# HGRN scores of a decoder trunk: a predicated copy in place of a masked product and an addition

## The chip, the core and the metric

The kernel runs on one core of a Trainium2 chip. The metric is device time in microseconds, from one launch that computes the whole step. Engines are called as in the profile: PE (TensorE matmuls) and PEld (its weight loads), DVE (VectorE), ACT (ScalarE), POOL (GpSimd) and SP (SyncE, which only issues transfers here). SBUF is the on-chip memory of 128 partitions, and a bank is one of the eight parts of PSUM, 512 float32 columns each, into which PE writes.

## What is computed

One layer of a decoder trunk for a prompt of 512 tokens and 8 samples of 8 tokens (576 rows of 1024 features, float32): a mixer block of four parallel branches, a cross attention into 256 memory tokens, and a mixture of 16 experts. The change lies in the fourth branch of the mixer, HGRN2, a gated linear recurrence with 4 heads of 128 keys and 128 values:

```
bcum = jnp.cumsum(lfc, axis=1)
diff = bcum[:, :, None] - bcum[:, None, :]
decay = jnp.exp(jnp.where(mask, diff, -jnp.inf))
att = jnp.einsum('bthk,bshk,btshk->bhts', qc, kc, decay)
o_intra = jnp.einsum('bhts,bshv->bthv', att, vc)
```

`lfc` is the logarithm of the forget gate of each token and key, `mask` lets token t see tokens s up to t. `att` holds the scores of a head; they weight the values. Everything else of the branch (the state carried from chunk to chunk, the norm, the output gate) is not touched.

## The kernel before

Everything is one function, `trunk`, which writes each engine's program out by hand, with semaphores between them. Work of the mixer is a list of steps made by `mixer_steps`, and every engine walks through the same list and does its own part of each step. The steps of HGRN are spread among those of the input projection ("z" steps, long runs of matmuls on the 576 rows, whose weights are split by POOL into a rounded part and a rest, L2456 and L2458), so that PE has projection work while the other engines prepare HGRN's operands. PE takes its steps strictly in this order.

Each of the four heads h has the steps prep, keys, state, diag, lev0 to lev8, out, norm. The scores of a head are held in the SBUF tile `att`, 128 partitions (s) by 576 columns: four blocks of 128x128 for the prompt (columns 0 to 511) and one of 64x64 for the samples. Since the decay between s and t cannot be written as one product over the whole block, it is done by levels: LEVELS is 64, 32, 16, 8, 4, 2, 1, and level l computes those pairs (s, t) that lie in the two halves of one span of twice the level's size. The pairs of different levels are disjoint, and with the diagonal they fill the triangle. Masks of zeros and ones for each level lie in the constants tile `cst`, from column C_MASK on, 128 columns per level. The levels of size 4 and less also have a block for the samples.

For each level, in this order of dependence:
- DVE subtracts cumulated logs (L1887 and L1888, both operands in SBUF), into `tmp`.
- ACT takes the exponential (L903).
- DVE scales the queries (L1901) and the keys (L1902), both operands in SBUF. L1902 raises the semaphore hg_x.
- PE waits for hg_x and multiplies keys by queries, four blocks of 128x128 into a bank named L{h}{l}, and a 64x64 block into a second bank M{h}{l} for small levels (`level`, all matmuls through the helper's line L1181).
- DVE multiplies the bank by the level's mask into the SBUF tile `att_m` (L1911), releases the bank, and adds `att_m` to `att` (L1916).

The diagonal (L1871) writes `att` first, in the step diag, so that it holds zeros off the diagonal. The levels are shifted against each other: in step lev{n}, DVE subtracts for level n, scales for level n-1, and adds the scores of level n-2. After the last addition of a head the semaphore hg_att is raised; PE's step out waits for it and multiplies the values by `att`. The step norm ends the head (ACT, then DVE).

`released(name)` waits until the bank's reader has finished, `arrived` until PE has filled it, and `link` makes the engine wait for its own last instruction. The tile `att_m` is also used in the step state (L1849) as an operand of a matmul.

Of the kernel before, what the change touches and what calls it, by code (L numbers as in the profile page):

```python
# [9 lines left out]
I32 = mybir.dt.int32  # L10
ALU = mybir.AluOpType
# [10 lines left out]
P = 128  # L22
# [335 lines left out]
def trunk(nc, x_p, x_s, mem, ck, cv, st_conv, st_h, st_pool, st_hg, ln_in_g, ln_in_b, w_in, b_in, sgu_g, sgu_b_ln,  # L358
# [20 lines left out]
    with ExitStack() as ctx:  # L379
# [7 lines left out]
        def sem(name):  # L387
            return ctx.enter_context(nc.semaphore(name))
# [175 lines left out]
        def arrived(eng, name):  # L564
# [16 lines left out]
        biased = sem("token_major_biased")  # L581
        hg_ln, hg_b, hg_e, hg_d, hg_k, hg_kd = (sem("hgrn_log"), sem("hgrn_cumulated"), sem("hgrn_decay"),
                                                sem("hgrn_tail_log"), sem("hgrn_tail"), sem("hgrn_keys"))
        hg_vm, hg_sub, hg_exp, hg_x, hg_att, hg_rs, hg_done = (
            sem("hgrn_values_masked"), sem("hgrn_level_log"), sem("hgrn_level_decay"), sem("hgrn_level_scaled"),
            sem("hgrn_scores"), sem("hgrn_rms"), sem("hgrn_head_done"))
        hg_stored = sem("hgrn_states_stored")
        pl_pad, pl_d = sem("pool_padded"), sem("pool_differences")
        lr_c0, lr_y, lr_u, lr_l = sem("lru_abs"), sem("lru_exp"), sem("lru_one_plus"), sem("lru_ln")
# [587 lines left out]
        def _(pe):  # L1177
# [110 lines left out]
            def hgrn(what, h):  # L1288
# [23 lines left out]
                elif what == "diag":  # L1312
                    pe.wait_ge(hg_ln, h + 1)
                    for half in range(2):
                        released(f"q{h}_{half}")
                    level(f"L{h}d", f"M{h}d", tmp[:, 3], q_all[:, h])
                elif what.startswith("lev"):
                    n = int(what[3:]) - 1
                    if 0 <= n < len(LEVELS):
                        pe.wait_ge(hg_x, len(LEVELS) * h + n + 1)  # L1320
                        x = tmp[:, 2 if n % 2 == 0 else 5]
                        level(f"L{h}{n}", f"M{h}{n}" if LEVELS[n] <= 4 else None, x, x)
                elif what == "out":
                    pe.wait_ge(hg_att, h + 1)
                    released(f"U{h}")
                    qe = f_all[:, h]
                    ps, fu = acquire(pe, f"OP{h}")
                    for c in range(4):
                        o = ps[:, P * c:P * c + P]
                        m = mm(o, i_tok[:, c, hc], att[:, P * c:P * c + P], True, c == 0)  # L1330
                        if c:
                            m = mm(o, s_pr[:, c - 1, :], qe[:, P * c:P * c + P], False, True)
                    m.then_inc(fu, 1)
                    pe.wait_ge(s0_landed, 16 * (h + 1))
                    ps, fu = acquire(pe, f"OS{h}")
                    mm(ps[:, 0:TS], i_tok[0:TS, 4, hc], att[0:TS, TP:T], True, False)
                    for b in range(NSEQ):
                        m = mm(ps[:, LSEQ * b:LSEQ * b + LSEQ], s_old[:, b, :], qe[:, TP + LSEQ * b:TP + LSEQ * b + LSEQ],
                               False, b == NSEQ - 1)
                    m.then_inc(fu, 1)  # L1340
                elif what == "norm":
                    released(f"OP{h}")
                    released(f"OS{h}")
                    ones = cst[:, C_ONE:C_ONE + P]
                    ps, fu = acquire(pe, f"SP{h}")
                    mm(ps[:, :], ones, tmp[:, 4, 0:TP], True, True).then_inc(fu, 1)
                    ps, fu = acquire(pe, f"SS{h}")
                    mm(ps[:, 0:TS], ones, tmp[:, 4, TP:T], True, True).then_inc(fu, 1)
# [389 lines left out]
        def _(dve):  # L1738
            seen = [0]

            def link(ins):

                seen[0] += 1
                ins.then_inc(dve_step, 1)
                dve.wait_ge(dve_step, seen[0])
# [65 lines left out]
            def cview(col, rows, shape):  # L1811

                return cst[0:rows, col:col + shape[1]].unsqueeze(1).to_broadcast([rows, shape[0], shape[1]])

            def hgrn(what, h):
# [58 lines left out]
                elif what.startswith("lev"):  # L1874
# [28 lines left out]
                    if n >= 2:  # L1903
                        l = n - 2
                        parts = [(f"L{h}{l}", 0, TP, (4, P), P)]
                        if LEVELS[l] <= 4:
                            parts.append((f"M{h}{l}", TP, T, (1, TS), TS))
                        for name, a, z, shape, rows in parts:
                            ps, fr = arrived(dve, name)
                            o = att_m[0:rows, a:z]  # L1910
                            dve.tensor_tensor(o.rearrange("p (a c) -> p a c", c=shape[1]),  # L1911
                                              ps[0:rows, 0:z - a].rearrange("p (a c) -> p a c", c=shape[1]),
                                              cview(C_MASK + P * l, rows, shape), ALU.mult).then_inc(fr, 1)
                            released(name)
                            s = att[0:rows, a:z]
                            ins = dve.tensor_tensor(s, s, o, ALU.add)  # L1916
                            if l == len(LEVELS) - 1 and a:
                                ins.then_inc(hg_att, 1)
                            else:
                                link(ins)  # L1920
                elif what == "norm":
                    dve.wait_ge(hg_rs, h + 1)
                    for half in range(2):
# [792 lines left out]
```

## Time and profile before

| | us |
|---|---|
| median of 3 runs | 1447.47 |
| lowest, highest | 1446.07, 1449.24 |
| span of the profiled execution, first to last instruction | 1444.2 |
| PE busy in it | 1313.3 |
| DVE busy in it | 810.9 |
| ACT busy in it | 557.8 |
| POOL busy in it | 461.2 |

Times in the rows further down are counted from the start of the profiled span. A group of instructions is given as line, engine, operation, output and inputs, with the busy time, the mean duration of one in ns, and the idle time of the engine in front of them. In a timeline each row is a start, a duration and an instruction, with the idle time in front of it and what ended it in brackets; an instruction's duration contains the time that it stood still after its start.

### The profile page before, as it was taken

How to read it: one execution, taken by the hardware profiler on the slowest of the kernel's cores; microseconds unless marked ns; L12 is line 12 of the kernel's file. 1: busy time of each engine (PE TensorE's matmuls, PEld its weight loads, DVE VectorE, ACT ScalarE, POOL GpSimd, SP SyncE). 2: the span in 40 equal slices, each digit the busy share in tenths (PEclk: the TensorE clock that was granted, in tenths of full speed). 3: DMA queues.
4: the chain of work that ended last, by engine and by line, in shares of the span. 5: the costliest groups of instructions: out<-in, count | busy, mean ns of one | idle time of the engine just before them, and what ended most of it. 6: DMA issues, size and time to landing. Idle time of an engine off the chain costs nothing.

```text
span 1444.2 us, 20949 instructions
## 1 busy us (share of the span) xinstructions
PE 1313.3 (91%) x8333; PEld 1174.6 (81%) x8333; DVE 810.9 (56%) x1075; ACT 557.8 (39%) x779; POOL 461.2 (32%) x329
## 2 busy tenths in 40 slices
PE   4997998989999897999999999987994999999985
PEld 4997998989888786889999889874993788888872
DVE  7138275483725677732232253133547799999866
ACT  1343421525320454410000001244214787888853
POOL 8465655554335332223333501501001000000042
PEclk9998999999999999999999999999895999999997
DMA  7453323332212221223434600628316899999973
GB/s 245 153 205 104 110 83 104 109 97 74 61 55 85 87 67 44 66 74 102 120 103 133 192 0 1 219 75 320 141 69 228 309 401 411 411 411 413 409 261 96
DMA packets 154958, 240.00 MB, mean 166 GB/s; under 512 B 7728, under 2 KB 112361, under 8 KB 146545
## 3 DMA queue, kind: packets, MB, share of 16 engines
q1 hardware_dynamic: 131616, 177.98, 35.2%
q0 software_dynamic: 15856, 51.53, 10.1%
q10 hardware_dynamic: 7393, 9.20, 1.8%
q8 instruction: 65, 1.06, 0.3%
q14 instruction: 28, 0.23, 0.0%
HBM read 218.80 MB, written 24.60 MB: 169 GB/s over the span
## 4 chain that ended last, share of the span: by engine, by line
PE 48%; ACT 3%; DVE 3%; issue 1%; DMA 1%; POOL 0%; DVEq 0%; POOLq 0%; ACTq 0%
PE bank L1181 46%; ACT kv_t L792 1%; PE bank L1646 1%; DMA kv_v<-in_cache_mem_v_dram 1%; PE bank L1206 0%; PE bank L1654 0%; PE bank L1509 0%; ACT pT L792 0%; ACT hs L1163 0%; DVE x_tok L1768 0%; DMA xg<-x_scratch,table 0%; DMA yb<-expert_rows,ints 0%; ACT hs L1159 0%; POOL ya L2638 0%; DVE x_tok L2401 0%
## 5 line engine op out<-in xcount | busy, mean ns | idle before, releaser
L2148 DVE TENSOR_TENSOR expert_weights_lo<-expert_weights,expert_weights_hi 128x2048 fp32r<-128x2048 f32 x96 | 218.4, 2290 | 34.7 <-ACT expert_weights_hi L1072 33.5
L1072 ACT ACTIVATE expert_weights_hi<-expert_weights 128x2048 fp32r<-128x2048 f32 x96 | 182.7, 1916 | 13.8 <-PE bank L1181 13.7
L1181 PE MATMUL bank<-x_hi,gate_weights_hi 128*128 128x288 f32 x512 | 164.1, 321 | 12.1 <-ACT gate L951 11.5
L1181 PE MATMUL bank<-x_lo,gate_weights_hi 128*128 128x288 f32 x512 | 152.6, 298 | 0.0
L1181 PE MATMUL bank<-x_hi,gate_weights_lo 128*128 128x288 f32 x512 | 152.5, 298 | 0.0
L1181 PE MATMUL bank<-x_hi,mixer_weights_hi 128*128 128x288 f32 x448 | 138.4, 309 | 0.9 <-ACT q_all L832 0.9
L1181 PE MATMUL bank<-x_lo,mixer_weights_hi 128*128 128x288 f32 x448 | 135.1, 301 | 0.0
L1181 PE MATMUL bank<-x_hi,mixer_weights_lo 128*128 128x288 f32 x448 | 134.8, 301 | 0.0
L1181 PE MATMUL bank<-ob,branch_weights 128*128 128x288 f32 (+1 forms) x512 | 134.5, 405 | 0.0
L2458 POOL TENSOR_TENSOR mixer_weights_lo<-mixer_weights,mixer_weights_hi 128x1024 fp32r<-128x1024 f32 x52 | 128.2, 2466 | 4.2
L951 ACT ACTIVATE gate<-bank,pc 128x288 f32<-128x288 f32 x64 | 31.9, 501 | 227.5 <-PE bank L1181 224.8
L2456 POOL CAST mixer_weights_hi<-mixer_weights 128x1024 fp32r<-128x1024 f32 x52 | 60.1, 1156 | 179.8 <-PE bank L1181 149.8
L1181 PEld LDWEIGHTS bank<-x_hi,gate_weights_hi 128*128 128x128 f32 x512 | 98.0, 191 | 16.8 <-issue 14.1
L1181 PEld LDWEIGHTS bank<-ob,branch_weights 128*128 128x128 f32 x512 | 93.4, 189 | 20.3
L2515 POOL CAST gate_weights_hi<-gate_weights 128x1024 fp32r<-128x1024 f32 x32 | 34.5, 1078 | 234.5 <-DMA gate_weights<-in_w_in_dram 234.5
L1181 PE MATMUL bank<-expert_weights_hi,xgT_hi 128*128 128x512 f32 x256 | 102.5, 400 | 4.7 <-DVE xgT_lo L2349 4.7
L2088 DVE TENSOR_TENSOR prod<-gate,bank 128x288 f32<-128x288 f32 x48 | 21.8, 454 | 142.0 <-PE bank L1181 124.3
L1181 PE MATMUL bank<-expert_weights_hi,xgT_lo 128*128 128x512 f32 x256 | 100.9, 394 | 0.0
L1181 PE MATMUL bank<-expert_weights_lo,xgT_hi 128*128 128x512 f32 x256 | 100.7, 393 | 0.0
L1181 PEld LDWEIGHTS bank<-x_lo,gate_weights_hi 128*128 128x128 f32 x512 | 98.0, 191 | 2.5
L2623 POOL DMA_INDIRECT xg<-x_scratch,table x16 | 23.8, 1490 | 232.5 <-PE bank L1646 211.2
L1181 PEld LDWEIGHTS bank<-x_hi,gate_weights_lo 128*128 128x128 f32 x512 | 97.8, 191 | 0.0
(450 smaller groups left out, 3251.8 us busy)
## 6 DMA issues: line engine op xcount, KB each, us to landing
expert_weights<-in_e_wg_dram SPq DMA_DIRECT2D x32, 1024.0 KB, 9.4
expert_weights<-in_e_wu_dram SPq DMA_DIRECT2D x32, 1024.0 KB, 10.2
expert_weights<-in_e_wd_dram SPq DMA_DIRECT2D x32, 1024.0 KB, 10.0
mixer_weights<-in_w_in_dram SPq DMA_DIRECT2D x36, 512.0 KB, 4.1
gate_weights<-in_w_in_dram SPq DMA_DIRECT2D x32, 512.0 KB, 4.0
branch_weights<-in_w_branch_dram SPq DMA_DIRECT2D x32, 256.0 KB, 3.7
kv_k<-in_cache_mem_k_dram POOLq DMA_DIRECT2D x8, 1024.0 KB, 7.4
kv_v<-in_cache_mem_v_dram POOLq DMA_DIRECT2D x8, 1024.0 KB, 6.0
```

What stands on the lines that cost most here:

```text
L792: act.activation(dst, ps[0:rows, cols[0]:cols[1]] if len(dst.shape) == 2 else ps[0:rows, cols[0]:cols[1]].rearrange("p (a b) -> p a b", a= ...
L951: act.activation(gate[:, b, :], bank[b][:, 0:HALF], ACT.Sigmoid, bias=pc[:, bass.ds(col, 1)]).then_inc(free[b], 1)
L1072: act.activation(w_hi[n % HIS][:], w_raw[n % RAW][:], ACT.Copy).then_inc(w_hi_done, 1)
L1181: return pe.matmul(out, lhsT, rhs, start=start, stop=stop)
L1646: m = pe.transpose(ps[:, P * e:P * e + P], xg[:, u, c:D:KD], ident)
L2088: dve.tensor_tensor(prod[:, half, :], gate[:, half, :], bank[nb][:, 0:HALF], ALU.mult).then_inc(free[nb], 1)
L2148: dve.tensor_tensor(w_lo[n % RAW][:], w_raw[n % RAW][:], w_hi[n % HIS][:].bitcast(F32), ALU.subtract).then_inc(w_lo_done, 1)
L2456: pool.tensor_copy(z_hi_of(n)[:], z_raw[n % Z_RAW][:]).then_inc(z_hi_done, 1)
L2458: pool.tensor_tensor(z_lo[n % Z_RAW][:], z_raw[n % Z_RAW][:], z_hi_of(n)[:].bitcast(F32), ALU.subtract).then_inc(z_lo_done, 1)
L2515: pool.tensor_copy(g_hi[d % 2][:], g_raw[d % 2][:]).then_inc(g_hi_done, 1)
L2623: return pool.indirect_dma_start(xg[:, u, :], None, x2_d, bass.IndirectOffsetOnAxis(ap=table[:, t:t + 1], axis=0))
```

## The change

The masked product into `att_m` and the addition to `att` become one predicated copy: where the level's mask, read as an integer, is not zero, the bank's value is written into `att`; elsewhere `att` keeps what it has. The bank is released by this copy. The semaphore hg_att goes, and PE's step out waits for the release of the last level's two banks instead.

```diff
-        hg_vm, hg_sub, hg_exp, hg_x, hg_att, hg_rs, hg_done = (
+        hg_vm, hg_sub, hg_exp, hg_x, hg_rs, hg_done = (
             sem("hgrn_values_masked"), sem("hgrn_level_log"), sem("hgrn_level_decay"), sem("hgrn_level_scaled"),
-            sem("hgrn_scores"), sem("hgrn_rms"), sem("hgrn_head_done"))
+            sem("hgrn_rms"), sem("hgrn_head_done"))
...
                 elif what == "out":
-                    pe.wait_ge(hg_att, h + 1)
+                    released(f"L{h}{len(LEVELS) - 1}")
+                    released(f"M{h}{len(LEVELS) - 1}")
                     released(f"U{h}")
...
                         for name, a, z, shape, rows in parts:
                             ps, fr = arrived(dve, name)
-                            o = att_m[0:rows, a:z]
-                            dve.tensor_tensor(o.rearrange("p (a c) -> p a c", c=shape[1]),
-                                              ps[0:rows, 0:z - a].rearrange("p (a c) -> p a c", c=shape[1]),
-                                              cview(C_MASK + P * l, rows, shape), ALU.mult).then_inc(fr, 1)
+                            dve.copy_predicated(att[0:rows, a:z].rearrange("p (a c) -> p a c", c=shape[1]),
+                                                cview(C_MASK + P * l, rows, shape).bitcast(I32),
+                                                ps[0:rows, 0:z - a].rearrange("p (a c) -> p a c", c=shape[1])).then_inc(fr, 1)
                             released(name)
-                            s = att[0:rows, a:z]
-                            ins = dve.tensor_tensor(s, s, o, ALU.add)
-                            if l == len(LEVELS) - 1 and a:
-                                ins.then_inc(hg_att, 1)
-                            else:
-                                link(ins)
```

## Rows read from the trace of the kernel before

**Rows 1.** The page: busy us of each engine, share of the span, instructions.

```profile
PE 1313.3 (91%) x8333; PEld 1174.6 (81%) x8333; DVE 810.9 (56%) x1075; ACT 557.8 (39%) x779; POOL 461.2 (32%) x329
```

**Rows 2.** DVE's groups: two by tile (ns min/median/max, first and last start), four by form.

```profile
L1911 DVE TENSOR_TENSOR att_m<-bank,cst x40: 216/685/694, 117.9 to 402.3; 128x512 f32<-128x512 f32 x28, 64x64 f32<-64x64 f32 x12
L1916 DVE TENSOR_TENSOR att<-att,att_m x40: 216/692/2553, 118.7 to 402.5; 128x512 f32<-128x512 f32 x28, 64x64 f32<-64x64 f32 x12
...
L1916 DVE TENSOR_TENSOR att<-att,att_m 128x512 f32<-128x512 f32 x28 | 34.6, 1237 | 1.0
L1911 DVE TENSOR_TENSOR att_m<-bank,cst 128x512 f32<-128x512 f32 x28 | 19.3, 688 | 24.5 <-PE bank L1181 24.4
L2019 DVE RECIPROCAL tmp<-tmp 128x576 f32<-128x576 f32 x4 | 15.0, 3754 | 0.1
L2182 DVE COPY oT<-bank 128x512 f32<-128x512 f32 x8 | 5.5, 692 | 18.5 <-PE bank L1181 18.5
```

**Rows 3.** PE's waits from 80 to 440 us: us in total, times, longest.

```profile
PE bank L1181 <- DVE tmp L1902: 20.0, 7, 4.9
PE bank L1181 <- DVE att L1916: 0.7, 1, 0.7
```

**Rows 4.** Timeline of PE: the matmuls behind these waits.

```profile
137.87 2.36 PE L1181 MATMUL bank<-tmp 128*128 128x128 f32 x10 [3.76 <-DVE tmp L1902]
...
204.50 1.16 PE L1181 MATMUL bank<-tmp 128*128 128x128 f32 x8 [1.27 <-DVE tmp L1902]
224.23 2.48 PE L1181 MATMUL bank<-tmp 128*128 128x128 f32 x10 [3.78 <-DVE tmp L1902]
244.01 0.71 PE L1181 MATMUL bank<-att,i_tok 128*128 128x128 f32 x4 [0.72 <-DVE att L1916]
308.50 1.91 PE L1181 MATMUL bank<-tmp 128*128 128x128 f32 x8 [4.86 <-DVE tmp L1902]
385.94 1.16 PE L1181 MATMUL bank<-tmp 128*128 128x128 f32 x8 [1.63 <-DVE tmp L1902]
```

**Rows 5.** Timeline of DVE in front of the wait at 137.87.

```profile
130.10 0.69 DVE L1911 TENSOR_TENSOR att_m<-bank,cst 128x512 f32<-128x512 f32 x1 [1.84 <-PE bank L1181]
130.82 2.54 DVE L1916 TENSOR_TENSOR att<-att,att_m 128x512 f32<-128x512 f32 x1
133.39 1.18 DVE L1887 TENSOR_TENSOR tmp<-tmp 128x288 f32<-128x288 f32 x1
134.49 2.59 DVE L1888 TENSOR_TENSOR tmp<-tmp 128x288 f32<-128x288 f32 x1
...
137.37 0.45 DVE L1902 TENSOR_TENSOR tmp<-tmp 128x288 f32<-128x288 f32 x1
```

**Rows 6.** Timeline of POOL in the same stretch.

```profile
130.42 2.39 POOL L2458 TENSOR_TENSOR mixer_weights_lo<-mixer_weights,mixer_weights_hi 128x1024 fp32r<-128x1024 f32 x1
132.76 1.50 POOL L2456 CAST mixer_weights_hi<-mixer_weights 128x1024 fp32r<-128x1024 f32 x1
134.34 2.43 POOL L2458 TENSOR_TENSOR mixer_weights_lo<-mixer_weights,mixer_weights_hi 128x1024 fp32r<-128x1024 f32 x1
```

**Rows 7.** Timeline of DVE in front of the wait at 308.50.

```profile
300.31 1.22 DVE L1916 TENSOR_TENSOR att<-att,att_m 128x512 f32<-128x512 f32 x1
...
303.97 1.65 DVE L1888 TENSOR_TENSOR tmp<-tmp 128x256 f32<-128x256 f32 x1
305.55 2.56 DVE L1901 TENSOR_TENSOR tmp<-q_all,tmp 128x256 f32<-128x256 f32 x1
```

**Rows 8.** Timeline of POOL in front of the wait at 308.50.

```profile
304.28 1.05 POOL L2456 CAST mixer_weights_hi<-mixer_weights 128x1024 fp32r<-128x1024 f32 x1
305.42 2.41 POOL L2458 TENSOR_TENSOR mixer_weights_lo<-mixer_weights,mixer_weights_hi 128x1024 fp32r<-128x1024 f32 x1
```

**Rows 9.** Windows: busy us of PE, PEld, DVE, ACT, POOL; PE's granted clock; DMA.

```profile
138.00:140.00 2.00, 2.00 (x10) 1.78 (x10) 1.93 (x5) 0.28 (x1) 0.00 (x0) 0.51 0.88 259
...
224.00:226.00 2.00, 1.77 (x8) 1.77 (x8) 1.93 (x5) 0.65 (x2) 0.00 (x0) 0.50 0.72 213
```

## The prediction

> **What bounds the kernel now.** Three views were read in this order. The page's busy shares come first: PE is busy for 91% of the span [rows 1], so the kernel as a whole is a queue of matmuls, and an operation on DVE matters only where PE stands still for it. The changed lines run from 117.9 to 402.5 us [rows 2], the stretch in which PE works through the input projection and takes the HGRN steps in between. The second view is the list of what PE waited for there [rows 3]: 20.0 us in seven waits for DVE's L1902, the product that hands a level's scaled keys to PE, and 0.7 us once for the addition L1916 itself, in front of the head's output. PE waits there for nothing else that the change touches, and 20.7 us is therefore all that can be had directly. The third view is the timeline of PE, DVE and POOL around each of these waits [rows 4 to 8]. It shows whether the removed addition lies in the chain that ends at the wait.
>
> **What the change removes.** In each head (four of them), seven levels have a 128x512 product (L1911) and an addition (L1916), and three also a 64x64 pair: 28 large and 12 small additions go. The large ones took 34.6 us in all, a mean of 1237 ns, while their products took 688 ns [rows 2]. The median addition is 692 ns and the longest 2553 ns; the longest product is 694 ns [rows 2]. So some additions stand still in the middle. The timeline tells why: the addition at 130.82 lasts 2.54 us while POOL splits mixer weights from 130.42 on for 2.39 us, and it ends just behind POOL's operation [rows 5, 6]. The additions read att and att_m, both in SBUF; the products read a bank and one SBUF mask and never stand still.
>
> **What it adds.** A predicated copy of the same 128x512, data from the bank, mask from SBUF. The trace of before has none. The nearest row is the product, 688 ns, which streams the same two operands and writes as many elements. From below, even DVE's plain copy of a 128x512 bank takes 692 ns [rows 2], so a predicate will not make it faster. From above, the pair it replaces is 0.69 + 0.03 + 0.69 = 1.41 us unstalled, and the slowest elementwise row is the reciprocal, 3754 ns for 576 columns [rows 2], 6.5 ns a column, which would make the copy 3.34 us. I take 0.69 us, by the product, which is nearest. The release of the bank moves with the copy, as it did with the product. PE's output step waits on two bank semaphores instead of one counter; the second is raised by the same DVE queue a moment after the first, so I cost it at nothing.
>
> **Where the chain gets shorter.** A DVE step is: subtractions of level n, scaling of level n-1, scores of level n-2. So in each head the scaling of levels 0 and 1 comes before any addition of that head. Three of the seven waits are of these levels (one is shown, 204.50, 1.27 us [rows 4]); with the four below subtracted from 20.0 they are 5.97 us, and the change leaves them alone. The other waits:
>
> 137.87 (3.76 us idle) and 224.23 (3.78) [rows 4] are level 4 of heads 0 and 1, with one pattern. At 130.10 DVE gets level 2's result from PE (a time PE sets), multiplies, adds until 133.36, subtracts twice (the second for 2.59 us), scales twice, and PE starts [rows 5]. POOL runs three operations against it: 130.42 for 2.39, 132.76 for 1.50, 134.34 for 2.43 us [rows 6]. Each of them holds up one DVE operation with two SBUF inputs: the addition, then the first subtraction, then the second. Without the addition the first subtraction starts at 130.82 and meets the same POOL operation, the second meets the next, and the scaling L1901 meets the third, which ends at about 136.55, some 0.2 us earlier because POOL too is held less. L1901 then ends near 136.87, L1902 at 137.24, PE starts at 137.29 in place of 137.87. The addition's 2.54 us are inherited by the operation behind it; only one short operation and POOL's 0.2 us come back: 0.58 us. By the same pattern the wait in head 1 gives 0.60.
>
> 308.50 (4.86) [rows 4] is level 2 of head 2. The addition at 300.31 took 1.22, L1901 stood 2.56 us from 305.55 on, until POOL's operation of 305.42 was over [rows 7, 8]. Moved up by one place, L1901 meets POOL's cast at 304.28 (1.05 us) and L1902 the operation of 305.42 (2.41 us), which ends at 307.83 [rows 8]; L1902 ends near 308.1, and 0.34 us come back. If L1901 slips in ahead of that cast, L1902 meets the cast instead and about 2.7 us come back.
>
> 385.94 (1.63) [rows 4] is level 2 of head 3, where POOL is idle: one clean addition with its hand-over, 0.69 + 0.03 = 0.72 us. 244.01 (0.72) [rows 4] is the output of head 1, which waited for the last additions; with a copy of 0.69 and 0.22 us in their place the result is there more than 2 us earlier, and the 0.72 us go.
>
> All other additions have cover: DVE waited 24.4 us for PE's level results [rows 2], so there a shorter step only waits longer. If that cover went, each would be worth 0.72 us.
>
> Sum: 0.58 + 0.60 + 0.34 + 0.72 + 0.72 = **2.96 us**. The Trainium skill (SBUF — State Buffer, Who interferes with whom) says that a DVE instruction with two SBUF inputs and a GpSimd instruction that reads SBUF exclude each other for a whole instruction, while one with a single SBUF input is left alone; the longest product and the longest addition here, 694 and 2553 ns [rows 2], agree, and by it the copy, with its data in a bank, does not stall. The same rule is what speaks against a large gain: an exclusive turn is handed on, and were the stall the addition's own, the sum would be 7.8 us.
>
> **The clock.** After 138 us and after 224 us PE runs at the lower of its two levels, 1.2 GHz (0.51 and 0.50 granted [rows 9]), and does half the work for a while behind the wait. The waits of this pattern stay 3.2 us long, so I expect the falls to stay and to cost what they cost: 0 in the sum. A spell that is 3 us longer or shorter is worth 1.5 us either way, which goes into the range.
>
> **From span to time.** The profiled span is 1444.2 us, 3.3 us under the median of 1447.47, and the page does not say how much of that is start and end and how much is the run. The same 3.3 us are put on the new span: 1444.2 - 3.0 = 1441.2, and with it **1444.5 us**. About 0.2% of this time, 2.9 us, is what a measurement can tell from no change, so the forecast lies just at that border, which is at 1444.6. PE's later work follows its own queue, and DVE, ACT, POOL and the weight loads behind it are released by PE, so I let the gain pass to the end whole.
>
> **Rivals.**
> - The stall goes with the addition: 2.57 + 2.58 + 1.25 + 0.72 + 0.72 = 7.8 us, 1439.7, and up to 4.5 us less if two waits get so short that the clock stays up. Against it: in the rows each POOL operation finds a DVE operation to hold up. 0.12.
> - L1901 slips ahead of the cast at 304.28: 2.96 + 2.4 = 5.3 us, 1442.1. For it: POOL computes nothing just before that cast. Against it: the second subtraction started in the same gap, at 303.97, and stood 1.65 us [rows 7]. 0.10.
> - The copy stalls as the addition did (it reads its destination, or the mask through the path that POOL also uses): the first two waits and the third give nothing, 1.44 us remain, 1446.0. Against it: the product reads the same operands. 0.13.
> - The time is given back: PE comes sooner to a wait whose end has not moved, half of the gain stays, 1446.0. Against it: what PE waits for later starts from PE's own results. 0.10.
> - Slower: the predicated copy runs at several cycles a column. Above 1.41 us it costs more than the pair. At the reciprocal's 6.5 ns a column it is 3.34 us, 1.93 us more in each of seven levels, 13.5 us a head, of which the 24.4 / 4 = 6.1 us that DVE waits for PE absorb a part; four heads cost 30 us, 1477. Against it: no row of a bank-reading DVE operation with two operands is that slow. 0.05, of which 0.01 stays under the border.
>
> **How the numbers follow.** The forecast has 0.50, with a range of its own from 1443.0 to 1446.0 (the clock's 1.5 us on both sides); a little over half of it, 0.28, lies below the border. Faster by over 0.2%: 0.28 + 0.12 + 0.10 = 0.50. Slower: 0.04. Within: 0.46. The range from 1440.5 to 1446.8 leaves out most of the first rival, the slow copy and the edges, about 2 in 10.
>
> **What would show it.** The copy's row: 28 of about 690 ns with no long ones. The 40 additions are gone, and with them 34.6 us of large ones, but DVE's busy time falls by less, since the operations behind them inherit stalls: the means of L1887, L1888 and L1901 rise. PE's wait for the scaling falls from 20.0 to about 18 us, the one of 0.7 us for the output is gone. Wrong would be: waits of levels 4 that fall by 2.5 us (the stall was not handed on), a copy with rows of over 2 us beside POOL, a copy over 1.41 us, or waits that shrink as said while the span does not.

## The result: 1445.5 us before, 1436.7 us after

| | before | after |
|---|---|---|
| median, us (20 runs of before, 19 of after) | 1445.46 | 1436.70 |
| ratio with its 95% interval | | 0.9939 [0.9926, 0.9952] |
| the profiled execution, time / span, us | 1446.07 / 1444.2 | 1436.27 / 1434.5 |
| PE's waits for the keys' scaling, 80 to 440 us | 20.0 | 15.1 |
| PE's wait for the scores | 0.7 | none |

The change makes the kernel some 8.8 us faster. The forecast was 1444.5 us, in a range of 1440.5 to 1446.8. The sign was right; the size was wrong by a factor of three. A twentieth run of the changed kernel, 2194.55 us at a mean granted clock of 0.557, was a slow one and is left out.

The page of the changed kernel, beside [rows 1]: busy us, share of the span, instructions.

```profile
PE 1310.5 (91%) x8333; PEld 1171.5 (82%) x8333; DVE 784.0 (55%) x1035; ACT 557.8 (39%) x779; POOL 461.7 (32%) x329
```

DVE's groups, beside [rows 2]: the copy by tile (ns least, median, longest), then three groups by form from 80 to 440 us. These lines of the code are one higher than before: L1888 and L1889 subtract, L1902 and L1903 scale. POOL's cast and split are L2450 and L2452 here.

```profile
L1911 DVE COPY_PREDICATED att<-cst,bank x40: 220/730/753, 118.1 to 391.0; 128x512 f32<-128x512 int32 x28, 64x64 f32<-64x64 int32 x12
...
L1911 DVE COPY_PREDICATED att<-cst,bank 128x512 f32<-128x512 int32 x28 | 20.7, 738 | 38.9 <-PE bank L1181 38.9
L1888 DVE TENSOR_TENSOR tmp<-tmp 128x288 f32<-128x288 f32 x12 | 14.1, 1178 | 0.4
...
L1902 DVE TENSOR_TENSOR tmp<-q_all,tmp 128x288 f32<-128x288 f32 x12 | 11.3, 940 | 0.1
```

The same two operations in the kernel before, in the same view:

```profile
L1887 DVE TENSOR_TENSOR tmp<-tmp 128x288 f32<-128x288 f32 x12 | 6.9, 579 | 0.4
L1901 DVE TENSOR_TENSOR tmp<-q_all,tmp 128x288 f32<-128x288 f32 x12 | 5.5, 455 | 0.1
```

The copy costs 738 ns, and its longest, 753 ns, shows that it never stood still. The 34.6 us of large additions are gone [rows 2], but DVE's busy time fell by 26.9 us only. Most of what is missing is in the operations behind the copy: the subtractions and scalings of all heads took 78.1 us in place of 69.7. The first subtraction of 288 columns rose from a mean of 579 to 1178 ns, the first scaling from 455 to 940 ns. They inherited the stalls. The second subtraction did not, though the prediction named it too: its mean over both forms fell from 659 to 599 ns.

Timeline of PE in the changed kernel: the matmuls behind its waits, beside [rows 4] (start, duration, instruction, idle time in front).

```profile
137.46 1.77 PE L1181 MATMUL bank<-tmp 128*128 128x128 f32 x10 [3.17 <-DVE tmp L1903]
204.02 1.16 PE L1181 MATMUL bank<-tmp 128*128 128x128 f32 x8 [1.27 <-DVE tmp L1903]
223.15 1.06 PE L1181 MATMUL bank<-tmp 128*128 128x128 f32 x5 [3.18 <-DVE tmp L1903]
...
302.18 1.16 PE L1181 MATMUL bank<-tmp 128*128 128x128 f32 x8 [1.76 <-DVE tmp L1903]
...
375.81 0.38 PE L1181 MATMUL bank<-tmp 128*128 128x128 f32 x1 [0.95 <-DVE tmp L1903]
```

| wait of PE | before | after | gain | forecast |
|---|---|---|---|---|
| head 0, level 4 | 3.76 | 3.17 | 0.59 | 0.58 |
| head 1, level 4 | 3.78 | 3.18 | 0.60 | 0.60 |
| head 1, output | 0.72 | none | 0.72 | 0.72 |
| head 2, level 2 | 4.86 | 1.76 | 3.10 | 0.34 |
| head 3, level 2 | 1.63 | 0.95 | 0.68 | 0.72 |
| sum | | | 5.69 | 2.96 |

Four of the five terms came out to within 0.04 us, and the wait of 1.27 us that belongs to a first level did not move. DVE and POOL in front of the wait at 137.46 show the turn that is handed on, beside [rows 5, 6].

```profile
130.27 0.73 DVE L1911 COPY_PREDICATED att<-cst,bank 128x512 f32<-128x512 int32 x1 [2.57 <-PE bank L1181]
131.04 2.26 DVE L1888 TENSOR_TENSOR tmp<-tmp 128x288 f32<-128x288 f32 x1
133.22 1.29 DVE L1889 TENSOR_TENSOR tmp<-tmp 128x288 f32<-128x288 f32 x1
134.44 2.60 DVE L1902 TENSOR_TENSOR tmp<-q_all,tmp 128x288 f32<-128x288 f32 x1
136.96 0.44 DVE L1903 TENSOR_TENSOR tmp<-tmp 128x288 f32<-128x288 f32 x1
```

```profile
130.60 2.39 POOL L2452 TENSOR_TENSOR mixer_weights_lo<-mixer_weights,mixer_weights_hi 128x1024 fp32r<-128x1024 f32 x1
132.94 1.26 POOL L2450 CAST mixer_weights_hi<-mixer_weights 128x1024 fp32r<-128x1024 f32 x1
134.28 2.44 POOL L2452 TENSOR_TENSOR mixer_weights_lo<-mixer_weights,mixer_weights_hi 128x1024 fp32r<-128x1024 f32 x1
```

POOL's three operations still hold up three of DVE's: the first subtraction, the second, and the first scaling, each one place further on than before.

The second part of the gain lies behind the waits, in PE's clock. Windows of PE, first of before, then of after: length, busy time with its instructions, granted clock (1.00 is 2.4 GHz, 0.50 is 1.2 GHz), DMA share and GB/s.

```profile
228.00:230.00 2.00, 2.00 (x10) 0.50 0.00 0
309.00:311.00 2.00, 2.00 (x11) 0.50 0.87 256
336.00:338.00 2.00, 2.00 (x10) 0.50 0.00 0
```

```profile
228.00:230.00 2.00, 2.00 (x18) 1.00 0.00 0
309.00:311.00 2.00, 2.00 (x18) 1.00 0.00 0
336.00:338.00 2.00, 2.00 (x17) 1.00 0.68 180
```

In each of these windows PE is busy throughout, and at the upper level it issues 17 or 18 matmuls where it issued 10 or 11. Added up as (1 - granted clock) over windows of one microsecond from 100 to 430 us, the lower level cost 15.4 us before and 10.2 us after. A spell at the lower level cost 1.7 us, or 3.4 us: seven spells before, two of them of 3.4 us, and five after, one of them of 3.4 us.

### The profile page after: what moved, and what is told of

The parts are those of the page before. It is cut to its first block, busy times and chain, and to the rows that moved or that the text cites. A ratio compares the mean times of both kernels' runs of the same rounds, so it can differ in the third digit from the quotient of the medians.

```text
span 1434.5 us, 20917 instructions
## 1 busy us (share of the span) xinstructions
PE 1310.5 (91%) x8333; PEld 1171.5 (82%) x8333; DVE 784.0 (55%) x1035; ACT 557.8 (39%) x779; POOL 461.7 (32%) x329
## 3 DMA queue, kind: packets, MB, share of 16 engines
q0 software_dynamic: 15856, 51.53, 10.1%
## 4 chain that ended last, share of the span: by engine, by line
PE 48%; ACT 3%; DVE 3%; issue 1%; DMA 1%; POOL 0%; DVEq 0%; POOLq 0%; ACTq 0%
PE bank L1181 46%; ACT kv_t L792 1%; PE bank L1647 1%; DMA kv_v<-in_cache_mem_v_dram 1%; PE bank L1206 0%; PE bank L1655 0%; PE bank L1510 0%; ACT pT L792 0%; DMA xg<-x_scratch,table 0%; ACT hs L1163 0%; DVE x_tok L1769 0%; DMA yb<-expert_rows,ints 0%; POOL ya L2632 0%; ACT hs L1159 0%; DVE x_tok L2395 0%
## 5 line engine op out<-in xcount | busy, mean ns | idle before, releaser
L2452 POOL TENSOR_TENSOR mixer_weights_lo<-mixer_weights,mixer_weights_hi 128x1024 fp32r<-128x1024 f32 x52 | 128.1, 2463 | 4.2
L2450 POOL CAST mixer_weights_hi<-mixer_weights 128x1024 fp32r<-128x1024 f32 x52 | 59.7, 1147 | 170.3 <-PE bank L1181 140.6
L2509 POOL CAST gate_weights_hi<-gate_weights 128x1024 fp32r<-128x1024 f32 x32 | 34.6, 1082 | 234.5 <-DMA gate_weights<-in_w_in_dram 234.5
## 6 DMA issues: line engine op xcount, KB each, us to landing
expert_weights<-in_e_wu_dram SPq DMA_DIRECT2D x32, 1024.0 KB, 10.2
```

The costliest lines, as they stand in the source:

```text
L2450: pool.tensor_copy(z_hi_of(n)[:], z_raw[n % Z_RAW][:]).then_inc(z_hi_done, 1)
L2452: pool.tensor_tensor(z_lo[n % Z_RAW][:], z_raw[n % Z_RAW][:], z_hi_of(n)[:].bitcast(F32), ALU.subtract).then_inc(z_lo_done, 1)
L2509: pool.tensor_copy(g_hi[d % 2][:], g_raw[d % 2][:]).then_inc(g_hi_done, 1)
```

## Two sums over all runs

Each run lists its span and its mean granted clock. Their product, N, is roughly the span that PE would have had at 2.4 GHz throughout, and the rest, C, is what the lower level cost. N counts waits and work; C counts the clock. The split is rough, since a low clock over an idle PE is counted in C too. The 41 runs of before were taken in three groups beside the experiments, whose means of N lie between 1382.4 and 1383.7 us and those of C between 59.7 and 61.9; a difference of about 1 us between two kernels is not told by this table. Means in us, with the standard error where there are several runs:

| kernel | runs | time | N | C |
|---|---|---|---|---|
| before | 41 | 1445.5 | 1383.3 ± 0.2 | 60.2 ± 0.4 |
| after | 19 | 1436.3 | 1378.8 ± 0.3 | 55.6 ± 0.7 |
| pair again in one place | 12 | 1441.4 | 1379.8 ± 0.4 | 59.7 ± 0.4 |
| copy in that place alone | 12 | 1444.3 | 1383.2 ± 0.4 | 59.3 ± 1.1 |
| before, three waits filled | 6 | 1437.9 | 1383.3 ± 0.5 | 52.7 ± 0.9 |
| after, large copies twice | 6 | 1439.1 | 1379.9 ± 0.7 | 57.0 ± 1.4 |
| after, three waits filled | 4 | 1433.7 | 1378.1 ± 1.1 | 53.7 ± 1.0 |
| scores one step later, copy | 5 | 1423.6 | 1369.4 ± 0.5 | 52.3 ± 0.9 |
| scores one step later, pair | 6 | 1439.5 | 1377.9 ± 0.6 | 59.7 ± 0.9 |
| scores one step later, copy, one wait filled | 4 | 1419.0 | 1370.4 ± 0.3 | 46.8 ± 1.6 |

From before to after N falls by 4.6 us and C by 4.6 us: by this split half of the gain is shorter waits and half is clock. The forecast had 2.96 and 0.

## The experiments

The theory from the rows so far: the waits shrink as in the table, head 2 by the slip of its scaling ahead of POOL's cast, and shorter waits keep the clock up. The rivals: head 2's gain has nothing to do with the copy there, or the clock's part is a chance of the one profile.

**The pair again in one place.** The changed kernel with product and addition in head 2's first level.

```diff
+                            if (h, l) == (2, 0):
+                                o = att_m[0:rows, a:z]
+                                dve.tensor_tensor(o..., ps..., cview(C_MASK + P * l, rows, shape), ALU.mult).then_inc(fr, 1)
+                                released(name)
+                                s = att[0:rows, a:z]
+                                link(dve.tensor_tensor(s, s, o, ALU.add))
+                                continue
```

> The changed kernel with the product and addition put back in one place of 28: head 2, level 0 (result exact). Theory A (one place and the clock): of the 9.7 us between the two traces, 3.1 us are the wait of PE in front of head 2's level 2 (4.86 to 1.76 us), because one scaling got its turn ahead of POOL's cast, and about 1.8 us the half-rate stretch that followed it. Then this kernel has that wait back at 4.5 to 4.9 us and is about 5 us slower than the changed one: some 4 us under the kernel before. Theory B (spread evenly): each of the 28 places brings about a 28th of the gain, and the clock goes its own way: 0.3 us slower than the changed kernel, the wait stays under 2.5 us.

Measured: 1441.33 us, 0.9975 [0.9961, 0.9988] of before. PE's matmul behind the wait in head 2, and two windows of PE:

```profile
307.96 2.08 PE L1181 MATMUL bank<-tmp 128*128 128x128 f32 x8 [4.93 <-DVE tmp L1903]
...
309.00:311.00 2.00, 2.00 (x10) 0.50 0.76 221
336.00:338.00 2.00, 2.00 (x10) 0.50 0.00 0
```

The wait is back at 4.93 us, and with it the half clock at 309 and at 336 us. This one place of 40 is worth 5.1 us of the 9.2 in the table of means: 1.0 ± 0.5 of N and 4.1 ± 0.8 of C.

**The copy in that place alone.** The mirror image: the kernel before, with the copy in head 2's first level only.

```diff
+                            if (h, l) == (2, 0):
+                                dve.copy_predicated(att[0:rows, a:z]..., cview(C_MASK + P * l, rows, shape).bitcast(I32), ps...).then_inc(fr, 1)
+                                released(name)
+                                continue
```

> The complement: the kernel before with the predicated copy in that one place only (result exact). Theory A: PE's wait in front of head 2's level 2 falls from 4.86 to about 1.8 us, the half-rate stretch at 308 to 312 us goes or gets shorter, and the kernel is 3 to 5 us faster than the kernel before; the other waits (3.76, 3.78, 0.72, 1.63) stay. Theory B: 0.3 us faster, the wait stays over 4 us.

> The kernel before with the copy in head 2, level 0 alone, once more, for a second profile: its first one showed a wait of 4.36 us there. If the program fixes the order, 4.3 to 4.4 us again; if it is a race, 1.7 to 1.9 us is possible, and then the half-clock stretches at about 311 and 338 us are gone.

Measured: 1443.85 us, 0.9992 [0.9978, 1.0006]: no difference that can be told. PE's matmul behind the wait in head 2:

```profile
310.62 1.52 PE L1181 MATMUL bank<-tmp 128*128 128x128 f32 x8 [4.36 <-DVE tmp L1902]
```

The wait in head 2 was 4.36 us, and 4.61 us in the second profile (a run of 1447.49 us); the short wait of 1.76 us that had been expected did not come. The one place gives almost nothing alone, though it takes away half of the gain when it is undone. The order of turns there was that of the forecast, L1901 held by the cast and L1902 by the split.

**The changed kernel once more.** Nothing is edited; it shows whether the short wait is fixed by the program.

> The changed kernel once more, as it is, for a second profile. Two readings of the short wait in head 2 (1.76 us at 302.18 in the first profile, 4.86 before) are told apart. If the order there is fixed by the program (the copy's shorter step), the wait is 1.6 to 1.9 us again, with L1902 done ahead of POOL's cast, and PE keeps 2.4 GHz behind it. If it is a close race that falls differently from execution to execution, the wait may be 4.2 to 4.5 us this time, with half clock at about 301 to 308 and at 332 to 336. The two waits of level 4 are 3.1 to 3.2 us in both cases.

Measured: 1442.37 us, one run, which lies inside the forecast's range. Head 2, first in the first profile of this kernel (two rows of DVE and one of POOL), then in this second one, where a row of PE ends the fence.

```profile
300.47 0.41 DVE L1902 TENSOR_TENSOR tmp<-q_all,tmp 128x256 f32<-128x256 f32 x1
300.80 1.33 DVE L1903 TENSOR_TENSOR tmp<-tmp 128x256 f32<-128x256 f32 x1
...
300.79 1.05 POOL L2450 CAST mixer_weights_hi<-mixer_weights 128x1024 fp32r<-128x1024 f32 x1
```

```profile
303.58 1.65 DVE L1902 TENSOR_TENSOR tmp<-q_all,tmp 128x256 f32<-128x256 f32 x1
305.15 2.56 DVE L1903 TENSOR_TENSOR tmp<-tmp 128x256 f32<-128x256 f32 x1
...
303.89 1.05 POOL L2450 CAST mixer_weights_hi<-mixer_weights 128x1024 fp32r<-128x1024 f32 x1
...
307.76 1.61 PE L1181 MATMUL bank<-tmp 128*128 128x128 f32 x8 [4.39 <-DVE tmp L1903]
```

L1902 starts 0.32 us ahead of the cast in the one and 0.31 us in the other. In the first it is done in 0.41 us, in the second it stands behind the cast and L1903 behind the split. So it is a close race, which falls differently in two executions of one program. In the two profiles of the copy in that place alone the scaling started 0.32 us ahead of the cast as well, and stood 1.66 and 1.67 us. Of five profiles that take this turn behind a copy (the fifth is of the changed kernel with filled waits, below), only the first shows the slip: its short wait is luck, and in the other four the order is that of the forecast. In the second profile the waits that the change touches gave 0.59, 0.56, 0.47, 0.68 and 0.72 us, **3.02 us in all, against the forecast 2.96**. The half clock at 309 and 336 us was there; that at about 400 us, behind a wait for POOL that all three profiles have, was in the other two (of before and of after) and not in this one.

**The three longest waits of the kernel before, filled.** Matmuls whose result is overwritten keep PE busy in the waits of level 4 (heads 0 and 1) and level 2 (head 2).

```diff
+FILL = {(0, 4): 26, (1, 4): 26, (2, 2): 34}
...
+                        if (h, n) in FILL:
+                            ps, _ = acquire(pe, f"L{h}{n}")
+                            for _ in range(FILL[h, n]):
+                                mm(ps[:, 0:HALF], x_hi[:, 0, 0:P], x_hi[:, 0, 0:HALF], True, True)
                         pe.wait_ge(hg_x, len(LEVELS) * h + n + 1)
```

> The kernel before with matmuls of constant operands, whose result is overwritten, put in front of PE's three long waits (heads 0 and 1 in front of level 4: 26 of 288 columns, about 3.4 us; head 2 in front of level 2: 34, about 4.4 us). The waits' ends do not move, so only the clock can change. Theory A (the half-rate stretches behind these waits cost about 1.7, 2.9 and 1.8 us): granted clock 1.00 behind all three, and 4 to 6 us faster than the kernel before. Theory C (the clock falls by the phase of something else, not by these waits): the stretches stay, no change within 1 us, or slower by the matmuls that outlast the waits.

Measured: 1438.48 us, 0.9950 [0.9934, 0.9966], without a change to any operation of DVE. PE's first filled wait (L1907 is L1902 of the kernel before), and three windows of PE:

```profile
137.94 1.42 PE L1182 MATMUL bank<-tmp 128*128 128x128 f32 x10 [0.41 <-DVE tmp L1907]
...
139.00:141.00 2.00, 2.00 (x16) 1.00 0.94 288
225.00:227.00 2.00, 2.00 (x17) 1.00 0.41 135
305.00:307.00 2.00, 2.00 (x18) 1.00 0.87 258
```

The matmul behind the wait starts at 137.94, against 137.87 before [rows 4], so the keys came no sooner; N is what it was. The clock stays up behind all three waits, and C falls by some 7.5 us (7.0 against the runs of before in the same group). The time fell by 6.7 us, where 4 to 6 had been expected. In the windows from 100 to 430 us the lower level costs 6.8 us in place of 15.4. With the falls behind the three waits the one at 336 us is gone too, which stands behind no wait. What hangs on these waits by way of the clock is thus measured by itself. It is no zero.

**The large copies twice.** Each large copy of the changed kernel is done two times, which makes its place about as long as the unstalled pair's.

```diff
+                            for again in range(2 if a == 0 else 1):
+                                ins = dve.copy_predicated(att[0:rows, a:z]..., cview(C_MASK + P * l, rows, shape).bitcast(I32), ps...)
+                                if a == 0 and again == 0:
+                                    link(ins)
+                            ins.then_inc(fr, 1)
```

> The changed kernel with each 128x512 copy done twice, one behind the other (result exact): DVE's step is then as long as with product and addition undisturbed (0.74 + 0.03 + 0.74 = 1.5 us against 1.41), but no operation with two SBUF operands is added. Theory A (what counts is where in POOL's sequence the step lands): head 3's wait comes back to 1.6 us (0.95 now); the waits of level 4 stay near 3.2 us, because the first subtraction waits for POOL's operation with or without the second copy; in head 2 the first subtraction starts at about 297.9, when POOL has just begun its long operation, and the wait comes back to 3 to 4.5 us. Together 3 to 5 us slower than the changed kernel. Theory D (it was the addition's standing still beside POOL that cost the time, not its length): the gain stays, within 1 us of the changed kernel.

Measured: 1438.79 us, 0.9955 [0.9938, 0.9972], 2 us over the changed kernel, for 28 more copies of about 0.74 us. That is less than the 3 to 5 us that had been expected, and the intervals of the two kernels overlap, so that here the waits decide and not the time. The first of the two waits of level 4:

```profile
136.35 1.57 PE L1181 MATMUL bank<-tmp 128*128 128x128 f32 x10 [3.18 <-DVE tmp L1903]
```

The waits of level 4 were 3.18 and 3.19 us, not moved, as it must be where POOL's operations set their end and not DVE's work. Head 3 lost its gain (1.71), the output's wait stayed away, and head 2 waited 4.27 us (the changed kernel had 1.76 and 4.39 in its two profiles).

**POOL that only writes.** From the 11th weight chunk on, POOL fills both weight tiles with zeros in place of splitting the weights, so the projection's results for these chunks are left out. Once with the pair of before, once with the copy.

```diff
+                if n >= 10:
+                    pool.memset(z_hi_of(n)[:].bitcast(F32), 0.0).then_inc(z_hi_done, 1)
+                    pool.wait_ge(z_hi_done, n + 1)
+                    pool.memset(z_lo[n % Z_RAW][:].bitcast(F32), 0.0).then_inc(z_lo_done, 1)
+                    return
```

> The kernel before, but from the eleventh weight chunk on POOL fills the two halves of the split weights with zeros instead of splitting (memsets that write SBUF and read nothing), so the projections of those chunks are left out; only the stretch from 100 to 420 us is compared. Theory A (POOL's reads and DVE's operations with two SBUF inputs take turns): no addition, subtraction or scaling stands still, the additions have a mean near 0.69 us and a maximum under 0.9; PE's waits in front of level 4 in heads 0 and 1 and of level 2 in head 2 fall from 3.8, 3.8 and 4.9 to under 1.5 us. Theory E (DVE stands still whenever POOL is busy, or for another reason): long additions of over 2 us stay.

> The same with the predicated copy. Theory A: against the run with the pair, each wait that a step bounds is shorter by the one clean addition, 0.65 to 0.75 us, and no more; the three waits differ by no more than that, and the sum of PE's waits for the scaling by 1 to 3 us. Theory E: the waits differ by the 2.5 us of a long addition.

Measured: 1406.48 us with the pair, 1415.18 us with the copy, one run each. The additions by tile, with the pair:

```profile
L1916 DVE TENSOR_TENSOR att<-att,att_m x40: 216/692/695, 113.6 to 371.4; 128x512 f32<-128x512 f32 x28, 64x64 f32<-64x64 f32 x12
```

No addition stands any more (the longest was 2553 ns [rows 2]), though 12 of the 40 run beside one of POOL's 0.95 us writes. One such pair, DVE and POOL:

```profile
221.65 0.69 DVE L1916 TENSOR_TENSOR att<-att,att_m 128x512 f32<-128x512 f32 x1
...
221.06 0.95 POOL L2459 MEMSET mixer_weights_lo<- 128x1024 f32 x1
```

All waits of PE for DVE between 100 and 440 us are gone, with pair and copy alike, those of the first levels too. So the 20.7 us of waits come from POOL's splitting. That holds for head 3 too, where POOL is idle when the wait ends: before, a scaling (L1901 at 380.22) stands 2.54 us for the split that starts at 380.07, and with memsets it takes 0.43. The Trainium skill (SBUF — State Buffer, Who interferes with whom) says that a GpSimd instruction that only writes leaves a DVE instruction with two SBUF inputs alone, and these rows agree. Pair and copy had been expected 1 to 3 us apart; N is 1362.5 us in both, and the 8.7 us between the two runs are in C (42.1 and 50.9). From 100 to 430 us the lower clock costs 3.4 us in both profiles, so that these 8.7 us lie outside the stretch that the change touches. Without the splits DVE's steps have cover, and there the copy saves nothing.

**Scores one step later.** The work on a level's scores goes one DVE step back, so that a result is taken up a step after it is there; the last two levels share the last step. Once with the copy, once with the pair of before.

```diff
-                    if n >= 2:
-                        l = n - 2
+                    for l in ([n - 3] if 3 <= n < 8 else [5, 6] if n == 8 else []):
```

> The changed kernel with the copy of a level's result moved one step later in DVE's order (behind the subtractions of three levels on instead of two), result exact. Then DVE doesn't wait for PE's product of a level in front of the next subtractions. Theory A: PE's waits in front of level 2 and higher (3.17, 3.18, 1.76, 0.95 us) go to under 1 us together, and with them the half-rate stretches behind 138 and 224 us; 9 to 12 us faster than the changed kernel would be all of it, 6 to 10 us is expected as PE meets the busy banks of the last levels. Theory F (DVE itself is full): the waits stay, no change within 2 us.

> The kernel before with product and addition moved one step later in the same way. Theory A (the pair costs only where its step ends PE's wait): nearly the same time as with the copy moved, within 3 us, so the copy is worth little once the step has slack. Theory F: the kernel before within 2 us, and the full distance to the copy stays.

Measured: copy 1422.82 us, 0.9840 [0.9822, 0.9858]; pair 1439.23 us, 0.9952 [0.9934, 0.9970]. PE's waits for the scaling and the scores from 80 to 440 us (in all, times, longest), first with the copy (scaling L1903), then with the pair (scaling L1902, addition L1915, product L1910):

```profile
PE bank L1181 <- DVE tmp L1903: 6.9, 5, 4.2
```

```profile
PE bank L1181 <- DVE tmp L1902: 10.7, 6, 4.2
PE bank L1181 <- DVE att L1915: 3.7, 2, 3.5
...
PE bank L1181 <- DVE att_m L1910: 0.7, 1, 0.7
```

Both gain against the kernel with the same operations in the old place, 14 us with the copy, where 6 to 10 had been expected, and 6 with the pair. The two had been expected within 3 us of each other and are 16 us apart. Half of that are waits, 6.9 against 15.1 us, and N says the same (8.5 us); the rest is C. With the pair the last levels' additions end up in front of the head's output, where POOL's split holds even a 64x64 addition. DVE in front of the wait of 3.47 us for the output of head 1, and PE's matmul behind it:

```profile
230.44 2.06 DVE L1915 TENSOR_TENSOR att<-att,att_m 64x64 f32<-64x64 f32 x1
...
234.37 1.99 DVE L1915 TENSOR_TENSOR att<-att,att_m 64x64 f32<-64x64 f32 x1
...
236.41 0.71 PE L1181 MATMUL bank<-att,i_tok 128*128 128x128 f32 x4 [3.47 <-DVE att L1915]
```

The 40 copies of the other version took 220 to 756 ns each. DVE's scalings still stand for POOL in it, two in a row for 1.63 and 2.61 us in head 2's level 2, but the step in front of them is a copy shorter than a pair and starts without PE's last result, and PE waits 0.64 us for them in place of 4.86:

```profile
294.73 1.63 DVE L1902 TENSOR_TENSOR tmp<-q_all,tmp 128x256 f32<-128x256 f32 x1
296.28 2.61 DVE L1903 TENSOR_TENSOR tmp<-tmp 128x256 f32<-128x256 f32 x1
...
298.95 1.16 PE L1181 MATMUL bank<-tmp 128*128 128x128 f32 x8 [0.64 <-DVE tmp L1903]
```

A stall that is handed on costs little where it is handed to a step with cover.

**Waits filled on top.** The same filling, in the changed kernel (22, 22 and 10 matmuls) and in the version with the later copies (28 matmuls in front of head 0's first level, where 4.15 us of wait are left).

```diff
+FILL = {(0, 4): 22, (1, 4): 22, (2, 2): 10}
```

```diff
+FILL = {(0, 0): 28}
```

> The changed kernel with 22, 22 and 10 matmuls whose result is overwritten put into PE's waits of level 4 in heads 0 and 1 and of level 2 in head 2. Theory (the gain of the change is one wait of 3 us, small waits of 1 to 2 us and about 4 us of clock): the clock behind the first two waits is what is still to be had, some 4 to 5 us: 1431 to 1433 us, ratio to before 0.990 to 0.992. Rival (the clock gives nothing back here because the change has already taken it): 1436 to 1438 us.

> The copy one DVE step later (1422.8 us) with 28 matmuls whose result is overwritten in the one long wait that is left, 4.15 us in front of head 0's first level. Theory (half clock follows a long wait and costs half of its own length): the stretch from 115 to 122 us goes, 3 to 4 us: 1419 to 1420 us. Rival (that stretch has another cause, it begins before the wait ends): 1422 to 1424 us.

Measured: 1433.65 us, 0.9908 [0.9886, 0.9930], and 1419.96 us, 0.9814 [0.9787, 0.9842]. The first is just over its forecast. Head 2's turn went the common way: behind the 10 matmuls 3.10 us of its wait are left, and its falls at 305 and 332 us are there. The falls behind the two waits of level 4 are gone, but two new ones came, behind the outputs of heads 0 and 1, where PE did not wait. PE in that kernel, a step of the output, and the granted clock after it:

```profile
153.06 1.95 PE L1182 MATMUL bank<-f_all,s_old 128*128 128x8 f32 x16
154.87 0.36 PE L1182 MATMUL bank<-mixer_weights_hi,mem_hi 128*128 128x256 f32 x1
...
156.00:158.00 2.00, 2.00 (x12) 0.50 0.00 0
244.00:246.00 2.00, 2.00 (x10) 0.50 0.39 131
```

In front of the fall PE ran 16 matmuls of 8 columns; the fall at 336 us in the kernel before also stands behind such a step. Filling a wait moves some falls and does not only remove them. The second kernel has the lowest time of all, some 26 us under before, though its interval overlaps that of the version without the filling. In its profile PE is at 2.4 GHz in every window from 100 to 430 us, so that with the one stretch of the theory three other spells are gone: 8.5 us in the windows, and 5.5 ± 1.8 in the means of C.

## Why the forecast was wrong

**The copy's price.** Right: 738 ns against 690, and never held up. The 48 ns more cost 0.04 us in head 3 and show nowhere else. The rivals of a slow copy and of a copy that stalls fell with the first rows.

**The stalls are handed on.** Right, to 0.04 us, in both waits of level 4 and both profiles of the changed kernel. The rival by which the stall goes with the addition needed waits 2.5 us shorter; they are 0.6 us shorter. Copies done twice left them unchanged, which is what a wait that POOL ends must do.

**Head 2: the term of 0.34 us.** Wrong by luck of the turn in one profile (3.10 us), close in another of the same kernel (0.47), and 0.50 and 0.25 with the copy in this place alone. The forecast had the mechanism of the larger value as a rival (0.10) and argued against it from one example of a lost turn. What failed here was to take a replay with a lead of 0.3 us as an order. It is a race; over many runs the place is worth 1.0 ± 0.5 us of N.

**The clock: the term of 0.** This is the larger error, 4.6 us, and the step that put the time outside the range. "The waits of this pattern stay 3.2 us long, so I expect the falls to stay" held behind head 0's wait, where the half clock lasts from 138 to 142 us as before. Behind head 1's it lasted half as long with a wait only 0.6 us shorter, in both profiles. The kernels with the pair in one place and with the copies twice have the copy there too, and show the same: a wait of 3.19 us and 1.7 us of clock. The two profiles with the copy in head 2 alone have the pair there, and show 3.78 us and 3.4 us as before. So this 1.7 us is the change's. The bound, "A spell that is 3 us longer or shorter is worth 1.5 us", counted one spell, while the kernel before has seven in this stretch, and the filled waits show that some 7.5 us hung on three waits. Which of the other falls stay away differs from execution to execution, so that what makes up the rest of the 4.6 us isn't settled. It isn't settled either why the copy in head 2's first level brings 0.9 us of C alone (within its error) and 4.1 us when the other 39 copies are there.

**From span to time.** The 3.3 us were a wrong pairing. The profiled span of 1444.2 us belongs to the run of 1446.07, so 1.9 us lie around it, and 1.8 us after. That was 1.4 us too much; the median of three runs that was shown, 1447.47, lies 2.0 us above that of the 20.

**Given back later.** The rival fell. What PE won up to 376 us, 10.1 us by the start of the matmul at 375.81 against 385.94 [rows 4], is in the end 9.7 us of span.

The sum, by the means: 9.2 us gained, of which 3.0 were forecast, 1.6 are waits beyond the forecast, and 4.6 are clock. Head 2 holds some 0.7 of the 1.6, its 1.0 less the 0.34 of the forecast; the other 0.9 is about twice its error, no more than the groups of runs of before differ among themselves, and has no place found for it. The range failed on the clock alone: without its 4.6 us the time would be about 1441, inside the range.

## What to carry to other kernels

Where an operation stands still for another engine, look at who is next in line before its stall is counted as a gain: the turn is handed on, and what helps is slack behind it. Taking up the scores one step later made that slack and was worth more on top of the copy (14 us) than the cheaper operation itself (8.8); with the pair it brought 6. And price PE's waits twice, once for the wait and once for the half clock behind it: some dozens of matmuls into a bank that is overwritten anyway tell that second price in one experiment, as long as the profile is read for falls that come elsewhere in their place.

## What the runs showed of the hardware

- A turn between DVE and POOL was decided both ways where DVE's operation started 0.32 us ahead of POOL's in the trace: it took 0.41 us in one profile and stood 1.66 and 1.67 us in others. The Trainium skill (SBUF — State Buffer, Who interferes with whom) says that the order of issue decides who blocks; the starts that the trace shows don't tell that order here.
- The lower clock also follows stretches in which PE is busy: behind 16 matmuls of 8 columns in 1.95 us it fell to 1.2 GHz in some executions and not in others (at 335 us in the second profile of the changed kernel, not in its first).
- In the fourteen profiles every spell at the lower clock from 100 to 430 us cost 1.7 us, or two or three times that, those behind no wait included.
- A predicated copy of 128x512 from a bank, with its mask in SBUF, takes 738 ns, and POOL's reading doesn't hold it up; of 64x64 it takes 223 ns.
